# Weight sums of the up projections on GpSimd, and loads that wait for the D group

**Profiler page.** One profiled execution on the slowest core, in us unless ns is written; L12 is line 12 of the kernel. 1 busy time (PEld: TensorE's weight loads), 2 busy tenths in 40 slices (PEclk: granted clock), 3 DMA queues, 4 the chain that ended last, 5 costly groups with the idle time before them and its releaser, 6 DMA issues.

```text
span 1478.4 us, 25114 instructions
## 1 busy us (share of the span) xinstructions
PE 1412.4 (96%) x8892; PEld 1242.7 (84%) x8892; DVE 994.7 (67%) x1655; ACT 715.4 (48%) x1223; POOL 178.8 (12%) x180
## 2 busy tenths in 40 slices
PE   7999988999999999999999999999999999999995
PEld 6888766689999999878798888757899999998784
DVE  3654165289999998454731877775799999984536
ACT  3222177537667676423224433452376767673231
POOL 0012010032222220000100100020322222200000
PEclk9999999999999999999998999989999999999998
DMA  5334341658778776544411211351377777753211
GB/s 190 109 107 134 85 153 58 207 146 168 166 164 164 158 165 181 187 155 153 154 59 58 86 58 57 107 188 46 115 168 170 163 160 162 168 173 114 81 63 65
DMA packets 223433, 194.59 MB, mean 132 GB/s; under 512 B 16594, under 2 KB 190466, under 8 KB 222930
## 3 DMA queue, kind: packets, MB, share of 16 engines
q1 hardware_dynamic: 177338, 160.28, 35.4%
q0 software_dynamic: 46016, 33.24, 13.7%
HBM read 176.93 MB, written 26.63 MB: 138 GB/s over the span
## 4 chain that ended last, share of the span: by engine, by line
PE 84%; DVE 8%; ACT 4%; issue 2%; DMA 1%; POOL 1%; SPq 0%; DVEq 0%; ACTq 0%; POOLq 0%
PE ps L916 36%; PE ps L1204 29%; PE ps L927 5%; PE ps L897 3%; PE ps L1217 2%; PE ps L1379 2%; PE ps L991 1%; PE ps L1025 1%; ACT w_hi L1528 1%; DVE arena L2406 1%; ACT attn_side L1512 1%; DVE w_lo L2360 1%; DVE w_lo L2061 1%; DMA out_gla_p<-arena 1%; PE ps L1276 1%
## 5 line engine op out<-in xcount | busy, mean ns | idle before, releaser
L916 PE MATMUL ps<-w_hi,xh_reg 128*128 128x512 f32 x768 | 307.6, 401 | 4.5 <-DVE x_reg L2259 2.5
L916 PE MATMUL ps<-w_hi,xl_reg 128*128 128x512 f32 x768 | 301.2, 392 | 0.0
L916 PE MATMUL ps<-w_lo,xh_reg 128*128 128x512 f32 x768 | 300.9, 392 | 0.0
L2061 DVE TENSOR_TENSOR w_lo<-raw,w_hi 128x2048 fp32r<-128x2048 f32 (+1 forms) x53 | 116.0, 2189 | 243.5 <-ACT w_hi L1528 243.5
L1528 ACT ACTIVATE w_hi<-raw 128x2048 fp32r<-128x2048 f32 (+1 forms) x55 | 100.9, 1834 | 217.3 <-PE ps L927 200.0
L1204 PE MATMUL ps<-xh_reg,w_hi 128*128 128x288 f32 x640 | 192.4, 301 | 3.0 <-DVE w_lo L2360 1.7
L1204 PE MATMUL ps<-xh_reg,w_lo 128*128 128x288 f32 x640 | 188.4, 294 | 0.0
L1204 PE MATMUL ps<-xl_reg,w_hi 128*128 128x288 f32 x640 | 188.3, 294 | 0.0
L916 PEld LDWEIGHTS ps<-w_hi,xh_reg 128*128 128x128 f32 x768 | 145.6, 190 | 36.3 <-issue 3.3
L916 PEld LDWEIGHTS ps<-w_hi,xl_reg 128*128 128x128 f32 x768 | 145.2, 189 | 31.2
L916 PEld LDWEIGHTS ps<-w_lo,xh_reg 128*128 128x128 f32 x768 | 145.7, 190 | 28.4
(11 more groups left out here) (250 smaller groups left out, 2684.8 us busy)
## 6 DMA issues: line engine op xcount, KB each, us to landing
raw<-in_ffn_w_up SPq DMA_DIRECT2D x120, 256.0 KB, 3.8
arena<-in_ffn_w_up SPq DMA_DIRECT2D x80, 256.0 KB, 3.3
raw<-in_ffn_w_down SPq DMA_DIRECT2D x40, 512.0 KB, 4.6
raw<-in_attn_w_in SPq DMA_DIRECT2D x24, 512.0 KB, 4.9
raw<-in_gla_w_in SPq DMA_DIRECT2D x24, 512.0 KB, 4.3
raw<-in_ffn_w_up POOLq DMA_DIRECT2D x40, 256.0 KB, 5.8
arena<-in_ffn_w_up POOLq DMA_DIRECT2D x40, 256.0 KB, 5.5
out_swa_s<-in_state_swa_kv SPq DMA_DIRECT2D x16, 496.0 KB, 6.5
```

Of the source, the lines that this page charges most:

```text
L916: mm = pe.matmul(out, lhs(i, a), rhs(i, b), start=first and i == 0 and a + b == 0, stop=last and i == ks - 1 and a == 1)
L2061: dve.tensor_tensor(w_lo[:, n % 2, 0:a], raw[:, n % 2, 0:a], w_hi[:, n % 2, 0:a].bitcast(F32), ALU.subtract).then_inc(lo_done, 1)
```

**Old kernel.**

- time, median of 3: 1480.28 us
- profiled execution, its own time: 1480.11 us
- its span: 1478.4 us
- granted TensorE clock, mean: 0.986
- TensorE busy (matmul): 1412.4 us, 96%
- VectorE busy: 994.7 us, 67%
- ScalarE busy: 715.4 us, 48%
- GpSimd busy: 178.8 us, 12%
- accumulating transfer of 256 KB, median from issue to landing: 5.5 to 5.8 us
- VectorE sum S2 or S4, mean of one: 0.68 to 0.69 us

**Reference program.**

```python
def conv_ffn(x, buf, w_up, conv_w, conv_b, w_down):
    T = x.shape[1]
    u = x @ w_up                       # (tokens, 1024) x (1024, 2 * 2816)
    ext = jnp.concatenate([buf.astype(u.dtype), u], axis=1)
    y = conv_b + sum(conv_w[j] * ext[:, j:j + T] for j in range(CONV_W))
    val, gate = y[..., :D_FF], y[..., D_FF:]
    return (jax.nn.silu(gate) * val) @ w_down, ext[:, -(CONV_W - 1):]
```

**Change tried.** GpSimd forms S2 and S4 of units 4 to 21, each after the accumulating transfers of its unit have landed and before it issues those of the next unit. VectorE keeps the sums of units 2 and 3. SyncE's wait for group D of the unit two back, which stood ahead of the load of A22 alone, now stands ahead of all loads of a unit.

```diff
@@ SyncE: next_blocks(j)
                     sp.wait_ge(up_lo["C"], times(j, 1, L - 1))
+                    sp.wait_ge(up_lo["D"], times(j, 1, L - 1))
                     load_s_blocks(l, j)
                     load_a_block(l, j, "A11")
                     load_a_block(l, j, "A12")
-                    sp.wait_ge(up_lo["D"], times(j, 1, L - 1))
                     load_d_block(l, j)
@@ VectorE: up(j)
                     lo_blocks("D", j)
-                    if feed >= 1:
+                    if feed >= 1 and is_unit(after, 3):
                         second_sum(after)
                     tap(before, 0, 1)
+                    if feed >= 1 and is_unit(after, 3):
+                        fourth_sum(after)
                     if feed >= 1:
-                        fourth_sum(after)
                         lo_blocks("B", after)
@@ GpSimd: ffn(l)
+                def sums(j):
+                    u = parity(j)
+                    W = l * SUMMED - WHOLE
+                    pool.wait_ge(s_added[u], fills(j, 32, l, SUMMED))
+                    pool.wait_ge(a_block_in[u], fills(j, 16, l))
+                    pool.wait_ge(up_lo["B"], times(j, 1, l * NJ - 1))
+                    pool.wait_ge(sums_ready, times(j, 2, 2 * W))
+                    pool.tensor_tensor(source("S2", u), source("A11", u), source("S1", u), ALU.add).then_inc(sums_ready, 1)
+                    pool.wait_ge(sums_ready, times(j, 2, 2 * W + 1))
+                    pool.wait_ge(b_block_in[u], fills(j, 16, l, SUMMED))
+                    pool.wait_ge(up_lo["D"], times(j, 1, l * NJ - 1))
+                    pool.tensor_tensor(source("S4", u), source("A12", u), source("S2", u), ALU.add).then_inc(sums_ready, 1)
+
                 with pool.Fori(2, NJ // 2) as i:
-                    add_blocks(unit(i, 0))
-                    add_blocks(unit(i, 1))
+                    for u in range(2):
+                        add_blocks(unit(i, u))
+                        sums(unit(i, u))
```

**Outcome.** The edit cost 2.1% of the run time.

| | before | after |
|---|---|---|
| time, median (lowest to highest), 4 runs each | 1476.87 us (1471.18 to 1480.9) | 1511.29 us (1502.15 to 1513.14) |
| ratio after/before, 95% interval | | 1.0213 (1.0185 to 1.0242) |
| span of the profiled execution | 1478.4 us | 1509.3 us |

The change makes the kernel slower by about 2.1%; the spans differ by 30.9 us. The ratios in this text are those on record; quotients of the medians differ from them by at most 0.2% (here 1.0233).

A forecast was written before the change was run, and what follows sets the result against it. The prediction took TensorE, busy 50.00 of 50 us, as the bound, stalled ahead of product M3: 36 x 1.2 us, about +43 us, gives 1522 us, between 1484 and 1560; slower by over 1% had chance 0.78.

The forecast's parts named there:

- VectorE's relief: Up stage: 2 x 0.68 us of sums taken from VectorE in each unit gain nothing by themselves, as TensorE has no gap.
- The path: Later loads delay accumulating transfers, S2 on GpSimd, group B's rounding and remainder, the gate's rest and product M3.
- the 4.9: A unit's S loads wait for the D remainder two units back and start about 4.9 us later.
- The stall of 1.2 us a unit: TensorE ahead of product M3: a stall of some 0.9 to 2.1 us in each of 36 units, taken as 1.2.
- its earlier landing: Second accumulating transfer lands at 488.0, 5.5 us counted from its issue's start, not 489.2 from its end; S2 at 489.7.
- The predicted +43 us: Whole kernel: 36 units times a 1.2 us stall, about 43 us slower.
- 1.64 us for S2: GpSimd forms S2 in about 1.64 us once the accumulating transfers have landed, ready at 489.7 to 490.8.
- its cycle of issues, landing and two sums: GpSimd per unit: 2.6 us of issue, the landing and two sums, about 11 us, with no room to catch up.

**Why the prediction was right, and which of its terms were not.**

- **The main cause: the two parts of the change together.** S2 and S4 are the sums that were moved; the loads of a unit now wait for VectorE's remainder of group D (the D remainder) two units back; group B (A12 and S2) is rounded on ScalarE, and VectorE takes its remainder (the B remainder); the gate's rest is a VectorE sum behind it that product M3 on TensorE waits for. Kernels with one part each are near the kernel before: GpSimd's sums with the early loads took 1480.62 us, the later loads with VectorE's sums 1482.28, against 1479.72. Both together took 1511.29. The late loads bring the accumulated blocks just when VectorE used to start S2 (11.50 against 11.27 us after the D remainder's end), so nothing is left to hide a slower S2 and a B remainder that stands behind S4. TensorE then waits for the gate's rest sum ahead of product M3 in each unit: 22.9 us in 38 waits, where there were 1.3 us in 2.
- **VectorE's relief gains nothing.** The prediction gave the sums taken from VectorE no gain, since TensorE had no gap to close. This step held. TensorE was busy 50.00 of 50 us in the steady up stage, and with GpSimd's sums and early loads VectorE is busy 43.14 in place of 45.87 us, TensorE still 50.00, and the time the same (ratio 1.0006).
- **The path.** The prediction led the delay from the loads over the accumulating transfers, S2, the rounding and the remainder of group B and the gate's rest to product M3. This held: the chain after goes through these steps. The forecast had 4.45 us from loads to accumulating transfers and 6.9 to 8.1 us from these to S2; measured were 4.39 and 6.87. It wrote that the loads come 4.9 us later, where its own rows give 4.75 (476.46 less 471.71); the loads started 0.24 us after the D remainder's end, so the 4.9 was nearer.
- **The stall of 1.2 us a unit was mis-sized; it is 0.87.** The prediction took the whole lateness of group B as lost in each unit; its earlier landing by itself gives 0.99 us (489.7 - 488.45 - 0.26), and it leaned to 1.2. But the loop runs from the D remainder of a unit, over M3 of the next, to the D remainder of the next but one; it closes after two units, so each unit pays half. From the D remainder's start to that M3 it lasts 19.73 us (471.83 to 491.56), before 18.07 (475.24 to 493.31): 1.66 us in two units, 0.83 in one; 0.09 more lies between M3 and the D remainder that closes the loop. The terms of the 1.66: S2 starts 0.23 us later and lasts 1.17 us longer (1.86 against 0.69); the B remainder starts 0.13 us earlier behind S2; from its start to the gate's rest's end it is 3.96 against 3.37 us, 0.59 more; 0.20 us of the slack ahead of M3 is used up. The predicted +43 us became +34 in the medians, +31 in the spans. That the two are so near is partly luck: the halving alone would have made some +22 us of the +43 (36 x 0.6), and the stretches of the next point, which the prediction left out, put some 15 us back.
- **The prediction left out that the two engines hold each other up.** It took 1.64 us for S2, and the B remainder at its old length. In the kernel with early loads, where VectorE stands idle beside it, S2 takes 1.28 us on GpSimd; beside a two-input instruction of VectorE whichever comes second is stretched: S2 to 1.86, the B remainder from 1.22 to 1.74 us. These are 0.22 us over the 1.64, and 0.59 us from the B remainder's start to the gate's rest's end, in a loop of two units. With late loads, moving S4 alone, which group B does not wait for, cost 1495.57 - 1482.28 = 13 us: in the trace VectorE's own order, with a B remainder of 1.86 us, set the pace there. Whether that part needs the late loads at all stays open, as S4 was not moved alone with early loads. Moving S2 too cost the other 16.
- **GpSimd was not short of time.** The prediction gave its cycle of issues, landing and two sums about 11 us with no room to catch up. From the accumulating issues to S4's end it is 10.5 us (477.68 to 488.20), and after that GpSimd waits 1.89 us for the next loads.

The Trainium skill, "SBUF — State Buffer", section "SBUF: two separate sides", states that a VectorE instruction with two inputs in SBUF and a GpSimd instruction that reads SBUF share a port pair, and that whichever starts first keeps it for the whole instruction while the other is blocked. The traces agree: in the changed kernel the tap issued at 485.18 ended 0.63 us after GpSimd's S2, the B remainder issued at 487.54 ended 1.08 us after S4.
The Trainium skill, "GPSIMD Engine Reference", section "Elementwise — side-by-side cycle accounting", gives a two-input add on GpSimd as 1.96 times VectorE's time at 2048 elements. Here at 512 elements it is 1.28 us to 0.69 us, 1.9 times, where VectorE is idle beside it.

**What to carry to other kernels.**

Where a chain of loads, transfers and work closes over more than one unit, count its whole length round the loop and divide by the units it spans: that is what a later load or a slower step costs. Where there are several loops, the longest quotient sets the pace: with S2 back on VectorE it was a loop of one unit in VectorE's own order, 11.82 us. Work moved off a busy engine that isn't the limit gained nothing here, and it cost where it landed on such a loop. A wait moved ahead of a load and a slower engine behind it can each be free or nearly so, as here, and together cost 2%, since both draw on the same slack.

**What the runs showed that was not expected.**

VectorE is busy longer with less work: 72 instructions fewer, 1006.2 in place of 994.7 us, because the time in which it stands behind GpSimd is recorded as busy: its taps (L2406) took 33.8 us more (145.6 to 179.4) and its remainders of 128x1024 17.8 us more (146.2 to 164.0), against 49 us of sums that it no longer forms. GpSimd, though mostly idle, is therefore no free place for VectorE's two-input work: where S4 went to GpSimd and the loads stayed late, a remainder of 1.22 us took 1.86, though it doesn't need S4's result.
